# Dividing the narrow fp32 products of a hybrid decoder layer over the two column sides of TensorE

## The edit

Every native fp32 product with 64 (or fewer) moving columns, which was one product with 128 stationary columns and 128 output partitions, becomes two products with 64 stationary columns each. The first writes output partitions 0 to 63, the second 64 to 127, so they use the two column sides of the array. The moving operand is the same for both. It applies to the levels of the inversion, the key-query product, the output of the last chunk, and the folds. The products with 128 or more moving columns, the transposes, the plan and the order of the work are not changed.

```diff
--- before.py
+++ after.py
@@ -836,9 +836,20 @@
                                               raw(n)[:, j * HALF:(j + 1) * HALF], start=k0 < 2, stop=k0 >= count - 2)
                 return mm
 
+            def narrow(out, lhs, rhs, start=True, stop=True):
+
+                for rows in (slice(0, P // 2), slice(P // 2, P)):
+                    mm = nc.tensor.matmul(out[rows], lhs[:, rows], rhs, start=start, stop=stop)
+                return mm
+
             def heads(out4, lhs, rhs):
                 for h in range(GH):
                     mm = nc.tensor.matmul(out4[:, h, :], lhs[:, h, :], rhs[:, h], start=True, stop=True)
+                return mm
+
+            def narrow_heads(out4, lhs, rhs):
+                for h in range(GH):
+                    mm = narrow(out4[:, h, :], lhs[:, h, :], rhs[:, h])
                 return mm
 
             def invert(u, s):
@@ -857,16 +868,16 @@
                     else:
 
                         pe.wait_ge(xs_ready, u + 1)
-                    heads(p_half(), lt, half_of(xs[:, :, :], n)).then_inc(p_done, 1)
+                    narrow_heads(p_half(), lt, half_of(xs[:, :, :], n)).then_inc(p_done, 1)
                 elif s >= 4:
                     n = s // 2 - 2
                     pe.wait_ge(p_copied, 5 * u + n + 1)
                     if n < 4:
-                        heads(x_half(), xts, prod_e).then_inc(xx_done, 1)
+                        narrow_heads(x_half(), xts, prod_e).then_inc(xx_done, 1)
                     else:
 
                         pe.wait_ge(kt_used, u + 1)
-                        heads(bank4(B_XT, P // 2), prod, half_of(xts[:, :, :], n, 1)).then_inc(xx_done, 1)
+                        narrow_heads(bank4(B_XT, P // 2), prod, half_of(xts[:, :, :], n, 1)).then_inc(xx_done, 1)
                 if s == 5:
 
                     pe.wait_ge(lt_ready, u + 1)
@@ -878,7 +889,7 @@
                     pe.wait_ge(vt_used, u + 1)
                     if last:
                         pe.wait_ge(q_ready, g + 1)
-                        heads(bank4(B_XT, TO), ks, q_all[:, g * GH:(g + 1) * GH, :]).then_inc(kt_done, 1)
+                        narrow_heads(bank4(B_XT, TO), ks, q_all[:, g * GH:(g + 1) * GH, :]).then_inc(kt_done, 1)
                     else:
                         for h in range(GH):
                             mm = nc.tensor.transpose(bank4(B_XT)[:, h, :], ks[:, h, :], ident[:, :])
@@ -908,9 +919,8 @@
                     pe.wait_ge(vnew_ready, u + 1)
                     if last:
                         for h in range(GH):
-                            nc.tensor.matmul(bank4(B_R, TO)[:, h, :], state[:, h, :], qd[:, h, :], start=True, stop=False)
-                            mm = nc.tensor.matmul(bank4(B_R, TO)[:, h, :], vnew[:, h, :], attn[:, h, :],
-                                                  start=False, stop=True)
+                            narrow(bank4(B_R, TO)[:, h, :], state[:, h, :], qd[:, h, :], stop=False)
+                            mm = narrow(bank4(B_R, TO)[:, h, :], vnew[:, h, :], attn[:, h, :], start=False)
                         mm.then_inc(o_done, 1)
                     else:
                         heads(bank4(B_R), kd, vnew).then_inc(state_done, 1)
@@ -1003,10 +1013,9 @@
                             pe.wait_ge(q_sum_ready, TILES[index][1] + 1)
                         for f in range(FB):
                             if q:
-                                nc.tensor.matmul(ps[:, bank, f * QN:f * QN + NB], q_bef[:, f * P:(f + 1) * P],
-                                                 fold[:, 0:NB], start=True, stop=True)
-                            mm = nc.tensor.matmul(ps[:, bank, f * width + n0:(f + 1) * width], own_sum[:, i % 2, f * P:(f + 1) * P],
-                                                  fold[:, :], start=True, stop=True)
+                                narrow(ps[:, bank, f * QN:f * QN + NB], q_bef[:, f * P:(f + 1) * P], fold[:, 0:NB])
+                            mm = narrow(ps[:, bank, f * width + n0:(f + 1) * width],
+                                        own_sum[:, i % 2, f * P:(f + 1) * P], fold[:, :])
                         mm.then_inc(fold_done, 1)
                     elif job == "fold" and stage == 3 and TILES[index][0] in "ow":
```

## The computation

```python
def hybrid_layer(x, ...):
    h = rms_norm(x, attn_norm)
    proj = h @ w_in                      # q, k, v, z, a, b, xb, yb, two merge gates
    ...
    o_gdn = gated_deltanet_branch(qkv, z, a, b, gdn_conv_w, gdn_a_log, gdn_dt_bias, gdn_norm)
    o_lru = rglru_branch(xb, yb, lru_conv_w, lru_conv_b, lru_w_a, lru_b_a, lru_w_x, lru_b_x, lru_lambda)
    merged = (jax.nn.sigmoid(gate_gdn) * (o_gdn @ w_branch_gdn)
              + jax.nn.sigmoid(gate_lru) * (o_lru @ w_branch_lru))
    x = x + merged @ w_out
    h = rms_norm(x, mlp_norm)
    x = x + jnp.square(jax.nn.relu(h @ w_up)) @ w_down
    return x

# inside the gated DeltaNet branch, per head and chunk:
    lower = jnp.where(strict, jnp.einsum('bhnid,bhnjd->bhnij', k_beta, k) * decay, 0.0)
    t_inv = lax.linalg.triangular_solve(eye + lower, eye, left_side=True, lower=True, unit_diagonal=True)
    ...
    v_new = u_n - w_n @ state
    out = q_dec @ state + qk @ v_new
    state = state * exp(g_last) + k_dec.T @ v_new
```

## Where the time went without the edit

| | us |
|---|---|
| time before, median of 3 runs | 1122.8 (1120.57 to 1136.55) |
| profiled execution, its own time | 1123.74 |
| its span, slowest core (core 0) | 1121.7 |
| spans of the 8 cores | 1105.0 to 1121.7 |
| PE busy | 956.7 (85%), 4744 matmuls |
| PEld busy | 547.6 (49%) |
| VectorE busy | 387.5 (35%) |
| ScalarE busy | 252.3 (22%) |
| HBM traffic | 271.1 MB, mean 242 GB/s |

### One profiled run, no edit

The page is one execution under the profiler, slowest core; times in us unless marked ns, Lnnn a source line. Parts: engine busy times, 40 slices in busy tenths (PEclk is TensorE's granted clock), DMA queues, the critical chain, the costliest instruction groups (busy, mean ns, idle before and its releaser), DMA issues.

```text
span 1121.7 us, 11855 instructions; the slowest of 8 cores (1105.0 to 1121.7 us)
## 1 busy us (share of the span) xinstructions
PE 956.7 (85%) x4744; PEld 547.6 (49%) x4744; DVE 387.5 (35%) x685; ACT 252.3 (22%) x378; POOL 15.7 (1%) x43
## 2 busy tenths in 40 slices
PE   4999969998997999999999799998677776666676
PEld 3776837776565577667776354343222221111122
DVE  4873764553445356565655332010000000000001
ACT  4653312320222024342431321021111110000000
POOL 2000000000000000000000000000000000000000
PEclk9999979998998999999999799999999999999999
DMA  8641366665664666667769999999999999999995
GB/s 271 200 147 44 114 154 156 155 160 163 146 175 131 156 182 167 173 188 176 187 168 340 340 332 273 344 343 341 336 346 343 337 342 348 335 341 349 333 339 220
DMA packets 69206, 271.88 MB, mean 242 GB/s; under 512 B 8576, under 2 KB 27136, under 8 KB 47264
## 3 DMA queue, kind: packets, MB, share of 16 engines
q1 hardware_dynamic: 67808, 266.86, 76.7%
q0 software_dynamic: 1344, 4.26, 1.0%
HBM read 266.31 MB, written 4.78 MB: 242 GB/s over the span
## 4 chain that ended last, share of the span: by engine, by line
DMA 45%; PE 42%; DVE 7%; issue 2%; ACT 2%; SPq 1%; DVEq 0%; ACTq 0%
DMA w_more<-w_stream_in 20%; PE ps L812 16%; DMA w_raw<-w_stream_in 15%; PE ps L835 10%; PE ps L841 10%; DMA w_late<-w_stream_in 6%; DMA w_early<-w_stream_in 3%; DVE y_t L1299 1%; ACT w_hi L1045 1%; PE ps L1008 1%; DVE w_lo L1290 1%; PE ps L929 1%; PE ps L978 1%; PE ps L991 1%; DMA kv_scratch<-s_t 1%
## 5 line engine op out<-in xcount | busy, mean ns | idle before, releaser
L812 PE MATMUL ps<-act,w_hi 128*128 128x512 f32 x768 | 260.1, 420 | 15.2 <-DVE w_lo L1290 13.3
L812 PEld LDWEIGHTS ps<-act,w_hi 128*128 128x128 f32 x768 | 142.0, 195 | 61.6 <-issue 31.2
L812 PE MATMUL ps<-act,w_lo 128*128 128x512 f32 x384 | 155.3, 404 | 0.0
L1623 DVE TENSOR_TENSOR x<-x,ps 128x256 f32<-128x256 f32 x8 | 3.4, 422 | 398.3 <-PE ps L1008 398.3
L835 PE MATMUL ps<-w_raw,own_f 128*64 128x512 f32 x388 | 97.5, 616 | 0.0
L835 PE MATMUL ps<-w_more,u_f 128*64 128x512 f32 x248 | 62.2, 618 | 34.3 <-DMA w_more<-w_stream_in 34.3
L812 PEld LDWEIGHTS ps<-act,w_lo 128*128 128x128 f32 x384 | 74.2, 193 | 17.9
L1290 DVE TENSOR_TENSOR w_lo<-w_raw,w_hi 128x1024 fp32r<-128x1024 f32 x42 | 51.2, 1219 | 73.1 <-ACT w_hi L1045 72.8
L835 PE MATMUL ps<-w_more,gate 128*64 128x512 f32 x232 | 56.9, 605 | 19.3 <-DMA w_more<-w_stream_in 19.3
L1045 ACT ACTIVATE w_hi<-w_raw 128x1024 fp32r<-128x1024 f32 x42 | 44.1, 1050 | 80.2 <-DMA w_raw<-w_stream_in 71.8
L1211 ACT ACTIVATE own_sum<-ps 128x512 f32<-128x512 f32 x16 | 9.6, 597 | 226.8 <-PE ps L835 226.6
(11 more groups left out here) (270 smaller groups left out, 1066.8 us busy)
## 6 DMA issues: line engine op xcount, KB each, us to landing
w_more<-w_stream_in SPq DMA_DIRECT2D x80, 1024.0 KB, 9.2
w_raw<-w_stream_in SPq DMA_DIRECT2D x120, 512.0 KB, 6.9
w_raw<-w_stream_in SPq DMA_DIRECT2D x49, 1024.0 KB, 9.1
w_late<-w_stream_in SPq DMA_DIRECT2D x30, 1024.0 KB, 9.2
w_early<-w_stream_in SPq DMA_DIRECT2D x24, 512.0 KB, 6.0
w_early<-w_stream_in SPq DMA_DIRECT2D x9, 1024.0 KB, 9.3
kv_scratch<-s_t POOLq DMA_DIRECT2D x16, 256.0 KB, 2.5
x_raw<-x_t_in SPq DMA_DIRECT2D x3, 1024.0 KB, 12.8
```

The costliest lines, as they stand in the source:

```text
L812: mm = nc.tensor.matmul(ps[:, bank, :], wt[:, SPLIT_INDEX[n] % SPLIT, w], a[:, k, :], start=first and kk == 0 and i == 0, stop=last and kk ...
```

## Timing with the edit

The edit saved 1.3% of the run time.

The changed kernel takes 1106.4 us (median of 4 runs; 1121.68 us for the kernel before on the same chips). The ratio is 0.9869 with a 95% interval of 0.9822 to 0.9917, so it is 1.3% faster, about 15 us.

A forecast was written before the change was run, and what follows sets the result against it. TensorE was taken to set the pace up to about 680 us, the weight stream afterwards. Of 46 us saved before that, about half was kept, leaving about 24 us, so 1099 us, with a range of 1078 to 1129 us.

The forecast's parts named there:

- The stream that sets the end: From about 680 us the weight stream binds at DMA share 1.00, 341 GB/s; earlier savings count in full, later ones are hidden.
- The cost of a divided pair: Delta-rule products and folds: a divided pair of 64-column matmuls takes about 60 ns in place of 116.
- the gross saving: Before the stream binds, some 690 delta-rule matmuls and 130 early folds save 820 x 0.056 = 46 us.
- The 116 ns: Eight delta-rule matmuls from 302.61 to the next group at 303.54: 116 ns each, seemingly set by the 128-column weight load.
- about half: Share of the 46 us kept after changes of array shape and exposed VectorE copies between levels, leaving about 24 us.
- 0.1 to 0.15 us for a change: A divided group between full-width products gets two changes of array shape, estimated at 0.1 to 0.15 us each.
- way to the slower side: Sides' loads and matmuls do not overlap; 820 additional matmuls at about 60 ns give about 1172 us; slower by over 2%: 0.08.
- Its reason that matmuls start in order: Given for keeping only about half: instructions double and the matmuls start in order; no separate size given.

## Afterwards

### Why the prediction was right, and which term was mis-sized

The forecast was 1099 us against 1122.8, with a range of 1078 to 1129 us. Measured were 1106.4 us, a ratio of 0.9869 (0.9822 to 0.9917), so the direction and the range held. A gain of 24 us was forecast and 15 us came. The forecast leaned to "faster by over 2%" (0.48, against 0.44 for within 2%), and it was 1.3%.

**The main cause.** The gain comes from the delta-rule products before the weight stream binds. With the division in these products alone, and the folds whole, the kernel took 0.9881 of the time before; with the folds alone it took 1.0003. In the profiled executions these products took 66.8 us until the last wide matmul before the change and 41.3 us after it, and that matmul came at 597.7 and 584.1 us (with the folds alone at 599.9, with the delta-rule products alone at 582.0).

**The stream that sets the end.** The prediction said that only savings before about 680 us count, since behind that the transfers bind. That held. The first of the long run of transfers on the chain of waits starts at 682.7 us before and at 668.4 us after, and the span follows by about as much (1121.7 and 1106.3 us). The folds, most of which are late, were busy 50.9 us before and 30.9 us after, and dividing them alone changed nothing within 0.3%.

**The cost of a divided pair.** The prediction took 60 ns for a pair of 64-column matmuls on the two sides, in place of 116 ns for one of 128 columns. It read this from 64-column loads of the direct products, two in 0.14 us and four in 0.20. Where a direct product follows, that held: 16 divided matmuls take 0.47 to 0.52 us to the next start, 59 to 65 ns a pair. The records show the sides at work together, each with a matmul every 58 ns. The Trainium skill says under "TensorEngine Tiling (Array Packing)", Key Properties, that different tiles can execute weight loads and matmuls in parallel; the trace agrees, with loads 6 ns apart on the two sides. The Trainium skill also puts the time of a weight load down to the columns, under "TensorE: Matmul & The Clock Gate", section "LDWEIGHTS (loading the stationary operand)". This case agrees, with 112 ns between starts for 128 columns and 58 ns for 64 on one side.

**The term that was mis-sized: the gross saving.** It was taken as 820 matmuls at 56 ns, 46 us. The count was about right (688 matmuls of the delta rule and 152 of the folds lie ahead of the stream), the 56 ns were not. Until the last wide matmul there are 584 delta-rule matmuls of this kind (as they stood before) and 104 of the folds. They saved 25.5 and 3.2 us, that is 44 and 31 ns each. The stretch from there to the end, with the other 104 and 48, gave 3.0 us in all.

The 116 ns were read from one group of eight matmuls with a direct product behind it, and so held a change of array shape. In the single records its matmuls start 112 ns apart, and 0.20 us pass from the last one to the direct product. Between full-width products there was no such change to pay before, and there are two after: one on entering the group, which delays its first matmul, and one on leaving it, which counts in the group's own time. The kernel before, then the kernel after, both core 4, a group and the full-width products behind it (start, us, engine, what):

```profile
239.17 1.00 PE L841 MATMUL ps<-decay,lt 128*128 128x64 f32 x8
240.01 0.60 PE L874 MATMUL ps<-ident,vs 128*128 128x128 f32 x4
```

```profile
236.59 0.69 PE L842 MATMUL ps<-decay,lt 128*64 128x64 f32 x16
237.20 0.66 PE L885 MATMUL ps<-ident,vs 128*128 128x128 f32 x4
```

This group went from 0.84 to 0.61 us. Of the 71 groups of eight, 35 have no direct product beside them, and their mean fell from 0.85 to 0.62 us, 29 ns for each matmul. The 15 groups between direct products fell from 1.05 to 0.48 us, 71 ns each: direct products use the two sides already, so the change of shape fell away. The direct products ahead of a group gave up 0.10 us each time, most of the 3.4 us by which they took less. So 32 us in all were saved, not 46.

**What came back.** The prediction kept about half of its 46 us, for changes of shape and for waits on VectorE. Of the 32 us measured, 13.6 arrived at the last wide matmul, 42%. In three other comparisons of a kernel with these products divided and one with them whole (the division in these products alone, and the two pairs told below), one profiled execution each, it was 51 to 58%. So about half was a fair share, and the gain fell short because the sum that it was taken from was too high.

TensorE was idle for 9.8 us more, and its wide and other products took 8.8 us more. Of these, 4.7 us are changes of shape on entering: at the 53 places where a divided group or fold stands behind full-width work, it starts later behind the last matmul, mostly 0.33 us after a wide one in place of 0.23. The prediction had 0.1 to 0.15 us for a change; this one costs 0.09. The Trainium skill states under "TensorEngine Tiling (Array Packing)", Key Properties, that a change of tiling mode drains the engine. The trace agrees, with these 0.09 us. Another 3.4 us are time at the lower clock level of 1.2 GHz: busy TensorE spent 28.7 us there, and 21.9 before. This part is uncertain, as it was 26.1 us in the execution with the delta-rule products whole and the folds divided, and 23.7 us in the one with only the delta-rule products divided.

The waits that grew, as means over the cores until the last wide matmul, are those for copies and small operations by VectorE: prod_e from 2.4 to 5.6 us, rs_t from 4.2 to 6.7, xts from 5.3 to 7.7. (prod_e and xts are what it copies between the groups of a unit, rs_t is a small reciprocal.)

Two of them show how a shorter group exposes what it had covered. First, VectorE's multiply-adds of the convolution of q (its taps) stand ahead of the copy in its queue. Before, on core 4, TensorE found prod_e ready; after, it waits for 2.98 us (start, us, engine, what, idle before). The kernel before, core 4:

```profile
317.35 2.69 DVE L1423 SCALAR_TENSOR_TENSOR yq<-xq,conv_par,yq 128x64 f32<-128x64 f32 x12
319.95 0.42 DVE L1524 TENSOR_TENSOR prod_e<-ps,level 128x256 f32<-128x256 f32 x1
```

```profile
320.55 1.10 PE L841 MATMUL ps<-prod_e,xts 128*128 128x64 f32 x8
```

The kernel after, core 4:

```profile
321.69 2.69 DVE L1432 SCALAR_TENSOR_TENSOR yq<-xq,conv_par,yq 128x64 f32<-128x64 f32 x12
324.29 0.42 DVE L1533 TENSOR_TENSOR prod_e<-ps,level 128x256 f32<-128x256 f32 x1
```

```profile
324.76 1.12 PE L842 MATMUL ps<-prod_e,xts 128*64 128x64 f32 x16 [2.98 <-DVE prod_e L1533]
```

In this pair of executions core 4 happens to be some 4 us later at this point after the change than before it. What counts is the distance between the engines: ahead of the taps VectorE split a weight piece, and it began that 5.4 us before TensorE's previous delta-rule group in the kernel before (313.19 and 318.61), and 2.7 us before it in the kernel after (317.52 and 320.23).

Second, the wait for rs_t leads back to a weight piece. The chain of waits of the kernel after, core 4 (start, us, what), and the matmul behind it:

```profile
232.95 13.14 DMA w_raw<-w_stream_in
...
246.16 7.02 DMA w_raw<-w_stream_in
...
253.20 1.06 ACT w_hi L1054
...
254.29 1.23 DVE w_lo L1299
...
256.59 0.07 DVE rs_t L1408
```

```profile
256.70 2.08 PE L988 MATMUL ps<-ident,rs_t 128*128 128x128 f32 x8 [6.02 <-DVE rs_t L1408]
```

And the same matmul in the kernel before, core 4:

```profile
258.02 1.87 PE L978 MATMUL ps<-ident,rs_t 128*128 128x128 f32 x8 [2.13 <-DVE rs_t L1399]
```

TensorE comes to this point about 5 us earlier than before, and the piece lands 1.3 us earlier. VectorE's queue holds the split of that piece ahead of rs_t, so TensorE waits for 6.02 us where it waited for 2.13. Transfers of weight pieces into w_raw make up 61 us of the chain until the last wide matmul, and 53 us before (means over the 8 cores).

**How far the loss is settled.** That a part of any saving in these groups is taken up by idle time is shown by a run in which every group issued its lower side first and then its upper side. Its delta-rule products took 18.1 us more than in the changed kernel, TensorE was idle for 8.1 us less, and the last wide matmul came 8.5 us later. No single waited-for engine explains the idle time. With three of four convolution taps left out nearly everywhere (VectorE busy 347 us in place of 387), with and without the change, the change was worth a ratio of 0.9852, and the idle time still grew by 7.2 us; the wait for prod_e then grew by 0.5 us in place of 3.2. With the loads of keys, values and decay rows moved to GpSimd's queue in both kernels it was worth 0.9795, and the idle time still grew by 6.3 us. So the order of the queues and the landing of the pieces are the likely rest, read from the chain and not isolated by a run.

The prediction's way to the slower side, that the sides would not overlap at this size, did not occur: in the single records the two sides start their matmuls some 10 ns apart. Its reason that matmuls start in order does not hold between the sides, as told at the end.

### What to carry to other kernels

Where native fp32 products move only 64 columns, the load of the 128 stationary columns set the pace here (112 ns between starts, against 58 for 64 columns on one side). Dividing the product over the two column sides more than halved a group of eight between direct products (1.05 to 0.48 us), and took about a quarter off one between full-width products (0.85 to 0.62). So take the size from starts in the same trace, group by group with its neighbours, and not from one group. Count only the products that lie ahead of the point where a transfer stream takes over, and expect a good part to come back where a fixed order puts other engines' work between the groups: here 32 us of shorter products gave 13.6 us at that point. Where the order can be chosen, divided groups look best placed beside work that already uses the two sides, since each change of shape cost 0.09 us and each one avoided gave 0.10 us back; no run here moved a group.

### What the hardware did that was not expected

The two column sides did not wait for each other in program order. With the eight matmuls of the lower side issued before the eight of the upper side, the upper side's first started at 302.55 us, while the lower side still had three to start, and the next group's first matmul, on the lower side, started at 302.84, before the last three of the group ahead of it on the upper side (302.90, 302.96 and 303.01). The records do not name the side, but these three carry the group's line and the last of them its semaphore increment, so they were issued before the one that started ahead of them. The Trainium skill says under "TensorE: Matmul & The Clock Gate", section "The mechanism", that matmuls start and end strictly in program order; for two column sides this case's records of starts differ from that, and the measurement decides.
